# Second expert weight in neighbouring row pairs, with stepped transposes of the activations

### What does this kernel compute?

```python
def expert_block(args):
    xb, e = args
    hc = xb @ w1[e] + b1[e]                      # w1[e]: 1024 x 2048
    gt = jnp.minimum(hc[:, :D_FF], SWIGLU_LIMIT)
    up = jnp.clip(hc[:, D_FF:], -SWIGLU_LIMIT, SWIGLU_LIMIT)
    glu = gt * jax.nn.sigmoid(SWIGLU_ALPHA * gt)
    return ((up + 1.0) * glu) @ w2[e] + b2[e]    # w2[e]: 1024 x 1024
```

### What does the change do?

Before, partition p of a slab s of the second weight holds rows 256 s + p and 256 s + 128 + p, as two pieces of 4 KB. After, it holds rows 256 s + 2p and 256 s + 2p + 1, which are neighbours in memory and make one piece of 8 KB. The transposes take the columns of the activations to match: the one for half h takes columns h, h + 2, h + 4 and so on of a quarter's 256, where it took 128 columns in a row. The same is done in the code for an expert's tokens beyond its room, which the traced run doesn't enter. `down`, which reads the slabs and `gT`, is not edited.

```diff
@@ load_slab
                 else:
-                    src = expert_w2[0].rearrange("e (s k p) n -> e p s k n", p=P, k=2)
-                    src = src[bass.ds(e, 1), :, c - NK, :, :] if not isinstance(e, int) else src[e:e + 1, :, c - NK, :, :]
-                    src = src.rearrange("e p k n -> (e p) k n")
-                    dst = ring[:, c, :].rearrange("p (k n) -> p k n", k=2)
+                    src = expert_w2[0].rearrange("e (s p k) n -> e p s (k n)", p=P, k=2)
+                    src = src[bass.ds(e, 1), :, c - NK, :] if not isinstance(e, int) else src[e:e + 1, :, c - NK, :]
+                    src = src.rearrange("e p n -> (e p) n")
+                    dst = ring[:, c, :]
                 sp.dma_start(dst, src).then_inc(slab_loaded[c], 16)
@@ turned_act
             def turned_act():
 
+                every = act_b.rearrange("p g (m h) -> p g h m", h=2)
                 for n in range(2):
                     for k in range(NG):
                         g, h = (NG * n + k) // 2, (NG * n + k) % 2
-                        ins = pe.transpose(ps[:, 6 + n, k * P:(k + 1) * P], act_b[:, g, h * P:(h + 1) * P], ident[:, :])
+                        ins = pe.transpose(ps[:, 6 + n, k * P:(k + 1) * P], every[:, g, h, :], ident[:, :])
                     yield ins
```

More of the change, by code:

```diff
@@ L676, in _ @@
                     for c in range(4):
-                        src = expert_w2[0].rearrange("e (s k p) n -> e p s k n", p=P, k=2)[bass.ds(e, 1), :, c, :, :]
-                        sp.dma_start(ring[:, NK + c, :].rearrange("p (k n) -> p k n", k=2),
-                                     src.rearrange("e p k n -> (e p) k n")).then_inc(ov_w, 16)
+                        src = expert_w2[0].rearrange("e (s p k) n -> e p s (k n)", p=P, k=2)[bass.ds(e, 1), :, c, :]
+                        sp.dma_start(ring[:, NK + c, :], src.rearrange("e p n -> (e p) n")).then_inc(ov_w, 16)
                     sp.wait_ge(ov_y, 32 * o + 32)
```

### Where does the old version spend its time?

How to read it: one execution, slowest core, us unless ns; L and a number is a source line. 1 busy time by engine, 2 the same in 40 slices (tenths; PEclk the granted TensorE clock), 3 DMA queues, 4 the chain that set the end, 5 groups by cost and what they waited for, 6 DMA issues and landing times.

```text
span 1635.7 us, 32775 instructions
## 1 busy us (share of the span) xinstructions
PE 1583.0 (97%) x13381; PEld 643.4 (39%) x13382; DVE 444.0 (27%) x973; ACT 247.5 (15%) x509; POOL 239.6 (15%) x382
## 2 busy tenths in 40 slices
PE   7999999999998899999999999999999999999993
PEld 4655556665455333333333333333333333333331
DVE  4105555423435421311122111211122112211122
ACT  3113333323321000000000100010000000010001
POOL 2000003442000111111111211111111211121101
PEclk9999999999999899999999999999999999999997
DMA  8121120611431899999999999999999999999986
GB/s 229 26 65 39 38 77 27 201 40 42 157 161 77 330 367 400 388 396 389 396 392 396 396 389 394 396 396 385 399 389 395 388 388 386 398 395 385 401 321 212
DMA packets 151342, 468.16 MB, mean 286 GB/s; under 512 B 31577, under 2 KB 73561, under 8 KB 118498
## 3 DMA queue, kind: packets, MB, share of 16 engines
q1 hardware_dynamic: 138498, 446.56, 70.9%
q0 software_dynamic: 12800, 20.98, 6.2%
HBM read 452.41 MB, written 19.29 MB: 288 GB/s over the span
## 4 chain that ended last, share of the span: by engine, by line
PE 94%; DVE 2%; issue 1%; DMA 1%; ACT 1%; DVEq 0%; SPq 0%; PEld 0%; POOL 0%; ACTq 0%; POOLq 0%; PEldq 0%
PE ps L1589 40%; PE ps L1607 13%; PE ps L1203 12%; PE ps L1611 7%; PE ps L1350 7%; PE ps L1539 4%; PE ps L1335 2%; PE ps L1563 2%; PE ps L1622 2%; PE ps L1312 1%; PE ps L1322 1%; ACT mixT L1006 1%; PE ps L1583 1%; PE ps L1596 1%; DMA ring<-x 0%
## 5 line engine op out<-in xcount | busy, mean ns | idle before, releaser
L1589 PE MATMUL ps<-ring,oT_fox 128*32 128x512 f32 x6144 | 667.9, 594 | 0.0
L1589 PEld LDWEIGHTS ps<-ring,oT_fox 128*32 128x32 f32 x6144 | 184.3, 110 | 460.1 <-issue 457.4
L1607 PE MATMUL ps<-ring,hT 128*32 128x512 f32 x2048 | 264.1, 592 | 0.0
L2150 DVE TENSOR_TENSOR mixT<-ps,mask 128x768 f32<-128x768 f32 x64 | 61.0, 953 | 632.5 <-PE ps L1589 632.5
L1611 PE MATMUL ps<-ring,hT 128*32 128x256 f32 x2048 | 154.8, 379 | 0.0
L1350 PE MATMUL ps<-hT,ring 128*128 128x512 f32 x304 | 137.0, 597 | 0.0
L1611 PEld LDWEIGHTS ps<-ring,hT 128*32 128x32 f32 x2048 | 61.3, 110 | 158.4 <-issue 158.4
L1130 ACT ACTIVATE mixT<-mixT 128x768 f32<-128x768 f32 x32 | 27.0, 845 | 610.9 <-DVE mixT L2154 610.9
L852 POOL COPY pT<-pT 96x32 bf16 (+1 forms) x64 | 13.7, 217 | 534.9 <-ACT hT L1140 525.8
L1203 PE MATMUL ps<-hT,ring 128*128 128x512 f32 x208 | 90.4, 593 | 0.0
L2179 DVE COPY hT<-ps 128x384 f32<-128x384 f32 x64 | 32.7, 552 | 185.9 <-PE ps L1622 185.9
(11 more groups left out here) (297 smaller groups left out, 1153.9 us busy)
## 6 DMA issues: line engine op xcount, KB each, us to landing
ring<-in_expert_w SPq DMA_DIRECT2D x384, 1024.0 KB, 16.6
ring<-in_w_in SPq DMA_DIRECT2D x28, 512.0 KB, 4.8
ring<-in_w_out SPq DMA_DIRECT2D x8, 512.0 KB, 9.0
ring<-in_w_in SPq DMA_DIRECT2D x1, 2144.0 KB, 12.5
xs<-in_x SPq DMA_DIRECT2D x4, 512.0 KB, 5.3
ring<-in_w_in SPq DMA_DIRECT2D x8, 256.0 KB, 3.6
ring<-in_w_proj_nsa SPq DMA_DIRECT2D x16, 128.0 KB, 2.8
ring<-in_w_proj_fox SPq DMA_DIRECT2D x8, 256.0 KB, 3.0
```

Source lines behind the costliest of these rows:

```text
L1589: ins = pe.matmul(wide(ps[TG * j:TG * j + TG, g, :]), xT[b][:, c, TG * g:TG * g + TG], up_slab(c, j), start=(c == 0), stop=(c == NK - 1), ...
L1607: pe.matmul(ps[TG * q:TG * q + TG, 4, :], gT[b][:, 2 * (q // 2) + h, TG * j:TG * j + TG], ring[:, NK + j, at:at + 512], start=False, stop= ...
L2150: return dve.tensor_tensor(to, half, b_up[:, 256 * n:256 * n + 256].unsqueeze(1).broadcast_to([P, NG, 256]), ALU.add)
```

### How long did it take before?

| what | before |
|---|---|
| time, median of 3 runs | 1638.59 us (1638.42 to 1640.12) |
| span of the profiled execution | 1635.7 us |
| TensorE matmul busy | 1583.0 us, 97% |
| TensorE weight load busy (overlaps the matmuls) | 643.4 us, 39% |
| VectorE busy | 444.0 us, 27% |
| ScalarE busy | 247.5 us, 15% |
| GpSimd busy | 239.6 us, 15% |
| moved by DMA | 468.16 MB in 151342 packets, mean 286 GB/s |
| chain that ended last | TensorE 94%, of it the up products 40%, the second products 20% |

### Faster or slower?

Run time stayed within half a per cent, up by 0.21%.

The changed kernel takes 1642.36 us where the kernel before takes 1638.51 us (medians of 20 runs each): a ratio of 1.0021, with a 95% interval of 1.0014 to 1.0028, and about 3.9 us by the medians. One of the 20 executions of the changed kernel was in a slower state, 2818.45 us at a granted clock of 0.556 where the others had 0.984 to 0.987; it is left out of the ratio, and without it the median is 1642.19 us. The measured time lies above the forecast range of 1636.8 to 1641.8 us. The profiled execution took 1641.60 us and has a span of 1639.9 us (1635.7 before).

The account below looks back on a forecast made before the run. The prediction took TensorE to bound the kernel where the change acts. Its sum was 1638.6 + 0 (quicker slab loads) + 0 (stepped weight load of the transposes) = 1638.6 us, range 1636.8 to 1641.8 us.

Parts of the forecast that it names:

- What bounds the kernel: In the experts: TensorE alone bounds the time, 33.31 us for each expert, with no wait for a weight slab.
- The 8 KB pieces are worth nothing: Loads of the second weight: quicker landing only lengthens about 13.7 us of slack and moves no matmul, worth 0 us.
- The stepped weight load keeps pace, at 0 us: Six transposes per expert, 0.81 us together: reading every second float, eight bytes apart, keeps pace and adds 0 us.
- The price of the other side: All 192 transposes: the stepped load runs at half pace, 0.135 us more each, 26 us in all, 1664 us; slower 0.16.
- The range: Whole kernel: the time was forecast to lie between 1636.8 and 1641.8 us.
- the likeliest case: Whole kernel: no change, 1638.6 us, with a chance of 0.80 for within 0.2%.

### Why was the prediction wrong?

**What bounds the kernel: right.** The prediction put the experts on TensorE alone, 33.31 us each with no wait for a weight slab. In the traces before and after, the chain of waits from 1000 to 1070 us holds nothing but TensorE's work, and the 0.11 us by which an expert became longer there is what its six transposes became longer.

**The 8 KB pieces are worth nothing: right.** It reasoned that a slab already lands some 13.7 us before it is needed. The changed kernel's slabs landed sooner (a median of 11.9 us against 17.0 between 1000 and 1100 us), and TensorE still waited for none of them. With the 8 KB pieces alone the kernel took 1637.79 us against 1638.87, ratio 0.9993 with an interval of 0.9984 to 1.0002, and an expert 33.30 us; a gain of up to 2.6 us is not excluded by the interval, but the chain shows none of it.

**The stepped weight load keeps pace, at 0 us: this step failed.** The prediction reasoned that the step is only eight bytes, and no row of the trace stood behind that. The weight load of a transpose, 128 columns, took 209 ns where it had taken 140, six transposes took 0.92 us where they had taken 0.81, and an expert 33.42 us where it had taken 33.31. This is the main cause: 32 x 0.11 = 3.5 us of the measured 3.9 us, and the other 0.4 us is less than the interval leaves open (2.3 to 4.6 us). It was shown by itself: with the old transfers and the stepped transposes alone the kernel took 1642.28 us against 1638.87, ratio 1.0018, and its load took the same 209 ns. The Trainium skill, page "SBUF — State Buffer", section "Door 1: The DMA port swizzle (why `[64,N]` ≈ `[32,N]`)", says that consecutive accesses to the same 16-byte line reach full bandwidth, so that float32 can be stepped by up to four elements for free. The measurements differ for TensorE's weight load: steps of two and of four floats both took 209 ns in place of 140. The page's penalty for each access that crosses to a new line does not tell four floats from six either, since at both steps every float lies in a line of its own, and the loads took 209 and 236 ns.

**The price of the other side: right in kind, seven times too large.** The prediction named the stepped load as the strongest way to be slower and priced it at 26 us, with two assumptions: the load would double, and a transpose would grow by the whole of it, since a load (140 ns) was about as long as a transpose's share of the time (135 ns). Both missed. The load grew by half, by 69 ns; and a transpose's share grew by only 0.11/6 = 18 ns. That 140 and 135 are nearly equal did not mean that the length of the load sets the pace: after the change the six loads of an expert, 6 x 209 ns = 1.25 us, are recorded within 0.79 us, so they overlap one another as well as the matmuls. In a run whose transposes took every sixth float, the load was 96 ns longer than before the change (236 ns), the share (1.00 - 0.81)/6 = 32 ns, and the kernel took 1645.61 us. The Trainium skill, page "TensorE: Matmul & The Clock Gate", section "Back-to-back issue gap", says that the spacing of a run of load and matmul pairs is set by both together, pipelined. The traces agree: the spacing moved, but by a quarter to a third of what the load did, counted from neighbouring floats.

**The range.** It ended at 1641.8 us, and the measured 1642.36 us lie 0.6 us above. A slowdown by a part of the load's growth had been left between the likeliest case and 1664 us, unpriced. Why a transpose's share grew by just 18 ns, and why the load is flat from two to four floats and longer at six, stays open: the runs give the numbers and no mechanism.

### What carries over to other kernels?

When an engine is busy without a gap, a layout change that tidies the transfers and moves the stepping into that engine's operands gives away time on the path for time off it, even if the step is only eight bytes. Here it gave 3.5 us of TensorE's time for sooner landings that no measured time shows. Ask which engine pays for each view, and price a stepped operand by a row for that very kind of read; without one, leave room for a cost of the size seen here, 14% on the run of transposes with two or four floats (0.81 to 0.92 us) and 23% with six (1.00 us). The recorded length of a weight load isn't its price: look at the distance between successive starts, or at the length of the whole run of pairs on the chain.

### What did the runs show of the hardware?

The float32 weight load of a transpose, 128 columns, took 140 ns from neighbouring floats, 209 ns from every second, 209 ns from every fourth and 236 ns from every sixth. The 140 ns are not those of every such load: the products in the two attention mixers, in the same trace of the kernel before, load 128 neighbouring float32 columns in 190 ns (median of 304). A load and matmul pair of 128 columns in a run of six took 135, 153, 153 and 167 ns of the chain (0.81, 0.92, 0.92 and 1.00 us divided by six). For the same 1 MB slab, 128 pieces of 8 KB landed sooner after issue than 256 of 4 KB, by the medians of the whole span 11.8 us against 16.6 in the first pair of traces and 13.3 against 14.3 to 15.3 in the experiments, with the rate under this steady demand unchanged (394 and 396 GB/s in the first pair).
